# Hybrid decoder step: five late GpSimd transfers, the softplus and one early weight split moved to other places in their engines' order

## What was changed

Three moves. GpSimd's five transfers (mask, retention gains, the sample's mask and gains, the retention state; 256, 256, 64, 64 and 256 KB) wait for half step 28 in place of 24. The softplus, a chain of small VectorE operations, goes from after half step 25's pieces to just ahead of the query norm in half step 11. In the early part the first weight piece of the second unit (kvC) is split ahead of the last pair of squares; the sums of squares are turned at half step 4 in place of 3 and evacuated at 5 in place of 4, the sample's scale comes ahead of the first scales on GpSimd, and the turn of the scales `r012` goes behind the key transposes.

```diff
-FEED += [("s", KD // 2 - 1, None, -1)]
-FEED += [("w", 1, 0, 3), ("w", 1, 1, 3), ("w", 1, 2, 4), ("w", 1, 3, 4), ("t", NCH, None, 4)]
+FEED += [("w", 1, 0, -1), ("s", KD // 2 - 1, None, -1)]
+FEED += [("w", 1, 1, 3), ("w", 1, 2, 4), ("w", 1, 3, 4), ("t", NCH, None, 4)]
 # TensorE, side(hs)
-                if hs == 3:
+                if hs == 4:
                     turn_sums()
                 if hs == 10:
-                    turn_scales("r012", (0, 1, 2))
                     pe.wait_ge(*xb_read(0, H - 1))
                     pe.wait_ge(S_["kn_set"], 1)
...
                     pe.transpose(g1[:, 0:P], kn_s[:], ident[:]).then_inc(S_["kcs_turned"], 1)
+                    turn_scales("r012", (0, 1, 2))
 # ScalarE, side(hs)
-                if hs == 4:
+                if hs == 5:
                     evacuate_turn("s567", col(SS + 5, 3), tr[:, 0:3])
-                if hs == 5:
                     act.wait_ge(S_["raw_read"], sample_ready("kvC"))
 # VectorE, side(hs)
                 if hs == 11:
+                    softplus()
                     dve.wait_ge(S_["q_pow"], 1)
 # VectorE, after_pieces(hs)
-                if hs == 25:
-                    softplus()
 # GpSimd
+            sample_scale()
             first_scales()
-            sample_scale()
...
-            pool.wait_ge(S_["hs_done"], XB_DONE)
+            pool.wait_ge(S_["hs_done"], HS_KV + 2)
             pool.dma_start(mask[:], io["c_mask"]).then_inc(S_["ret_in"], 16)
             pool.dma_start(ret_g[:], io["ret_g"].partition_broadcast(P)).then_inc(S_["ret_in"], 16)
             pool.dma_start(mask_s[:], io["c_mask_s"]).then_inc(S_["ret_in"], 16)
             pool.dma_start(ret_g_s[:], io["ret_g_s"]).then_inc(S_["ret_in"], 16)
             pool.dma_start(s0[:], io["state_ret"]).then_inc(S_["s0_in"], 16)
```

## The program it belongs to

```python
h = _rmsnorm(x, norm_g)
proj = jnp.einsum('btd,de->bte', h, w_in)
qa, ka, va, ga, xb, gb, qc, kc, vc, gc = jnp.split(proj, SPLIT_IDX, axis=-1)
oa, s_new = _retention(qa, ka, va, s0)                       # chunks of 128 tokens
oa = _rmsnorm(oa, ret_g)
ob, h_new, conv_new = _rglru(xb, conv_buf, h0, pos0, ...)    # width-4 conv, gates, scan
qc = _rmsnorm(qc, q_g); kc = _rmsnorm(kc, k_g)
oc, k_new, v_new = _swa(qc, kc, vc, ..., sinks)              # window of 128 keys, sink logit
mixed = jnp.concatenate([oa * silu(ga), ob * silu(gb), oc * silu(gc)], axis=-1)
y = x + jnp.einsum('bte,ed->btd', mixed, w_out)
# in _rglru:
log_a = -LRU_C * r * jax.nn.softplus(-lam)                   # lam: 512 values
```

## Where the time went without the edit

| | |
|---|---|
| median of 3 runs | 261.53 us |
| the profiled execution, its own time | 262.56 us |
| its span, slowest core (core 2) | 260.8 us |
| spans of cores 0 to 7 | 256.9, 259.9, 260.8, 257.8, 259.1, 257.7, 258.0, 259.4 us |
| granted TensorE clock | 0.992 on core 2, 0.999 on core 1, 1.0 on the others |
| TensorE busy (core 2) | 250.9 us, 96% |
| VectorE, ScalarE, GpSimd busy | 147.2, 145.8, 31.4 us |

### One profiled run, no edit

The page is one execution under the profiler, slowest core; times in us unless marked ns, Lnnn a source line. Parts: engine busy times, 40 slices in busy tenths (PEclk is TensorE's granted clock), DMA queues, the critical chain, the costliest instruction groups (busy, mean ns, idle before and its releaser), DMA issues.

```text
span 260.8 us, 4647 instructions; the slowest of 8 cores (256.9 to 260.8 us)
## 1 busy us (share of the span) xinstructions
PE 250.9 (96%) x1812; PEld 211.8 (81%) x1812; DVE 147.2 (56%) x321; ACT 145.8 (56%) x284; POOL 31.4 (12%) x71
## 2 busy tenths in 40 slices
PE   5999999999999999979997999999999999999995
PEld 4999787999899989957765787576887768889985
DVE  1797686529565993508903489365199926700301
ACT  3796567992376223327299974697943799213000
POOL 3001200893000000400001002000000000000000
PEclk9999999999999999997999999999999999999999
DMA  6999599968992569599650002002020202104652
GB/s 166 304 321 314 170 278 336 319 248 221 282 270 96 161 185 293 128 286 282 232 197 0 0 3 80 0 0 83 0 80 0 84 1 80 45 0 161 163 204 83
DMA packets 12134, 40.13 MB, mean 154 GB/s; under 512 B 1648, under 2 KB 2304, under 8 KB 12112
## 3 DMA queue, kind: packets, MB, share of 16 engines
q1 hardware_dynamic: 10752, 36.54, 45.0%
q0 software_dynamic: 928, 2.76, 4.1%
q10 hardware_dynamic: 432, 0.54, 0.6%
HBM read 38.36 MB, written 1.73 MB: 154 GB/s over the span
## 4 chain that ended last, share of the span: by engine, by line
PE 77%; DMA 8%; ACT 5%; DVE 5%; POOL 2%; issue 1%; ACTq 0%; POOLq 0%
PE product L546 12%; PE product L547 12%; PE product L548 12%; PE gate L919 5%; DMA raw<-in_w_units 3%; PE sample L635 3%; PE sample L546 3%; PE gate L781 3%; PE state L794 3%; PE product L576 3%; DMA raw<-in_w_out 3%; DVE w L1289 3%; PE sample L547 2%; PE sample L548 2%; DMA slices<-in_first_slice 2%; PE product L919 2%
## 5 line engine op out<-in xcount | busy, mean ns | idle before, releaser
L546 PE MATMUL product<-w,xr_hi 128*128 128x512 f32 x120 | 49.7, 414 | 0.0
L547 PE MATMUL product<-w,xr_hi 128*128 128x512 f32 x120 | 48.0, 400 | 0.0
L548 PE MATMUL product<-w,xr_lo 128*128 128x512 f32 x120 | 47.8, 398 | 0.0
L1000 ACT ACTIVATE w<-raw,ng 128x512 fp32r<-128x512 f32 x48 | 31.1, 715 | 20.8 <-DMA raw<-in_w_units 17.6
L1289 DVE SCALAR_TENSOR_TENSOR w<-raw,ng,w 128x512 fp32r<-128x512 f32 x48 | 33.1, 748 | 16.0 <-ACT w L1000 16.0
L546 PEld LDWEIGHTS product<-w,xr_hi 128*128 128x128 f32 x120 | 23.0, 192 | 9.3 <-issue 4.2
L548 PEld LDWEIGHTS product<-w,xr_lo 128*128 128x128 f32 x120 | 23.0, 192 | 5.4
L547 PEld LDWEIGHTS product<-w,xr_hi 128*128 128x128 f32 x120 | 22.9, 191 | 4.4
L546 PE MATMUL product<-xr_hi,w 128*128 128x384 f32 (+1 forms) x64 | 20.2, 316 | 0.0
L547 PE MATMUL product<-xr_lo,w 128*128 128x384 f32 (+1 forms) x64 | 19.8, 309 | 0.0
L548 PE MATMUL product<-xr_hi,w 128*128 128x384 f32 (+1 forms) x64 | 19.7, 308 | 0.0
(11 more groups left out here) (307 smaller groups left out, 482.2 us busy)
## 6 DMA issues: line engine op xcount, KB each, us to landing
raw<-in_w_units SPq DMA_DIRECT2D x32, 512.0 KB, 7.6
raw<-in_w_out SPq DMA_DIRECT2D x12, 512.0 KB, 3.3
raw<-in_x_T SPq DMA_DIRECT2D x10, 512.0 KB, 8.5
slices<-in_slices SPq DMA_DIRECT2D x7, 448.0 KB, 9.7
raw<-in_x_rows SPq DMA_DIRECT2D x4, 512.0 KB, 7.0
x_res<-in_x_res SPq DMA_DIRECT2D x1, 528.0 KB, 8.3
next_rows<-in_x_rows SPq DMA_DIRECT2D x1, 512.0 KB, 10.3
bias<-in_c_bias POOLq DMA_DIRECT2D x1, 512.0 KB, 5.4
```

The lines of the kernel that those rows point to most:

```text
L546: pe.matmul(out, a_hi, b_hi, start=first, stop=False)
L547: pe.matmul(out, a_hi, b_lo, start=False, stop=False)
L548: return pe.matmul(out, a_lo, b_hi, start=False, stop=last)
L1000: ins = act.activation(w_part(a, 0)[:, k, :], src[:, kk * GW:(kk + 1) * GW], ACT.Copy, scale=ng[:, k:k + 1])
```

## A guess before measuring

TensorE, busy 96% of the span, bounds the kernel. Core 2 gains 1.9 + 2 + 1.7, about 5.6 us, core 1 1.7 + 1.1 + some 0.5 = 3.3 us, ending near 256.6 us of span; forecast 257.8 us, from 256.0 to 259.8.

## Timing with the edit

The edit saved 1.7% of the run time.

The kernel after takes 257.19 us, the median of 4 runs (257.04 to 257.36). Beside it the kernel before took 261.53 us, the median of 3 runs. The ratio of the two is 0.983, 95% interval 0.981 to 0.9855: 1.7% faster, some 4.3 us. The profiled execution of the kernel after took 257.04 us; its spans by core lie between 254.2 and 255.2 us, where before they lay between 256.9 and 260.8 us.

A forecast was written before the change was run, and what follows sets the result against it.

The forecast's parts named there:

- Where to look: TensorE's few waits around the first key unit: 1.9 us for weights and 1.7 us for gates on core 2, 1.1 us on core 1.
- The transfers: GpSimd's five, in front of the key unit's last weights: moving them wins core 2 its 1.9 us wait and some 2 us of clock.
- The softplus as a gain of its own: Taking its 5 us off VectorE before the key row scaling nearly ends the 1.7 us and 1.1 us waits on every core.
- the early reordering: Early part, where TensorE already has no wait: frees ScalarE but pays nothing, perhaps 0.2 us at the turned scales.
- The softplus' new place: In a 4.77 us VectorE wait for GpSimd: about 5.4 us of chain delays the query norm 0.6 to 1 us, met with slack.
- The way to the other side: Later query norm holds back a conv-input bank read wanted at 62 us, clock is lost, early scales come late: 262.5 us.
- The sum: Core 2 gains about 5.6 us, core 1 only 3.3 us; core 1 then sets the end near 256.6 us of span.

## Afterwards

### Why the prediction was right, and where its reasons were not

The forecast was 257.8 us, from 256.0 to 259.8, and faster with chance 0.90; 257.19 us was measured. The direction and the size hold. The main cause is the move of GpSimd's five transfers: with it alone the mean span of a core falls from 258.4 to 254.7 us, as far as with the whole change. The kernel's time, set by its slowest core, is then 258.12 us, ratio 0.989 (0.984 to 0.994); with everything but the softplus' move it is 256.60 us, ratio 0.981 (0.978 to 0.984), beside 0.983 (0.981 to 0.9855) for the whole change.

- **Where to look: right.** TensorE is busy 96% of the span, so only its few waits could be won, and they lay around the first key unit. The forecast named a late load of weights on some cores and late VectorE and ScalarE results on all. These waits are gone or down to 0.3 us, and with them the low granted clock behind the longest: on core 2 it was 0.60 from 116 to 120 us before, after 1.9 us of waiting, and is 1.0 throughout after the change. 0.60 is a mean between the two levels, 1.2 and 2.4 GHz; matmuls of 512 columns started 0.42 us apart at the lower one and 0.23 us at the higher. The Trainium skill, "TensorE: Matmul & The Clock Gate", Part 1, says that the default is the throttled clock and that activity releases it; the trace agrees in so far as the fall came behind the idle stretch.

- **The transfers: right in kind, priced a little low, credited with far too little.** They were priced at 3 us of the memory's time, 896 KB at the profile page's 282 to 286 GB/s. GpSimd's queue took 3.3 to 4.8 us of the 16 DMA engines' time, 4.0 in the mean of the cores, and with the transfers alone moved ScalarE got the key unit's last weights 3.2 to 4.9 us earlier, 3.9 in the mean. What failed is the credit: the prediction gave them only the wait for weights on core 2, 1.9 us, and its clock, some 2 us, and nothing on a core without such a wait. Such a core, core 0, went from 256.9 to 253.6 us with them alone moved. They start at 121 us now, not near 124 as forecast, and still land in time: the mask is read at 137.7 us. Weights issued from 104 to 112 us landed 6.3 to 9.8 us after issue (medians of the eight cores), and 3.9 to 5.1 us once the transfers had gone. With transfers and softplus moved and 384 of the 896 KB put back the mean is 5.15 us, between 7.15 us with all in front and 4.35 us with none. The Trainium skill, "DMA: Bandwidth & Descriptors", section "Issuing engines are not separate DMA queues", says that transfers of all issuing engines run on the same 16 DMA engines and interleave; by that rule GpSimd's inputs and SyncE's weights share their time, and the trace agrees: on core 2 they took 47.5% and 15.5% of it between 104 and 112 us.

- **The softplus as a gain of its own, 1.7 us at the gates and 1.1 us at the value split on every core: this step failed.** The prediction took VectorE's lateness as the softplus' cost. But VectorE stood waiting for the key unit's last weights before it began the softplus, 7.8 us on core 0 and 8.9 us on core 2. Nor were the value splits ready behind it, as the prediction had it: on core 2 ScalarE made the high parts that they need only from 118.49 to 124.96 us, while the softplus ended at 124.04 us. With the transfers alone moved the last weights came earlier, the softplus started at 112.31 us in place of 115.56 us on core 0, and everything behind it moved up by as much. The wait for the value split vanished on the seven cores that had one, and the gates' fell to 0.4 to 0.8 us, also on cores that had not waited for weights before. The late weights and the softplus lay one behind the other in one chain; whichever goes frees most of what TensorE waited for. With the softplus alone moved the kernel takes 259.62 us, ratio 0.995 (0.992 to 0.998), and the mean span of a core falls by 2.5 us. On top of the transfers' move it is worth nothing: 254.6 us with both against 254.7 us. Beside the early reordering as well it costs: the whole change has 254.7 us, and 254.1 us with the softplus put back.

- **The softplus' new place: its delay was near, the slack behind it wrong.** Ahead of the query norm it was to delay that norm by 0.6 to 1 us, met by TensorE with slack. The norm came 1.16 us later, between two cores that had left the first unit at the same time, and TensorE did meet it with slack. But VectorE's read of a conv-input bank behind it, which stood in the prediction only as the way to a slower kernel, makes TensorE wait 0.7 us on every core. Part of that is the turned scales' later place: with the early part as before, and transfers and softplus moved, the wait is 0.3 us or less, and a wait of 0.2 to 0.5 us at the scales, which the change removes, is back. The way to the other side was thus real, but 0.7 us against some 5 us of gains. Its other half, early scales that come late, did not happen.

- **The early reordering pays next to nothing: right.** The forecast was perhaps 0.2 us at the turned scales. Alone it gives a ratio of 1.001 (0.998 to 1.003); the wait there, 0.2 to 0.3 us, is gone, and the mean span of a core is 258.0 us in place of 258.4. With the softplus moved too that is lost again at the bank read: without the early reordering the kernel takes 257.09 us.

- **The sum: right by terms that make up for each other.** Core 1 was to set the end, as it lagged and had only 3.3 us to win. Its lag was no property of the core: its last matmuls of the first unit started at 24.8 us, those of the other seven between 21.7 and 23.3 us. In the profiles of other variants other cores are as late (24.6 and 25.1 us on cores 0 and 6, 24.9 us on core 2), and none is in that of the kernel after (23.3 us at most). The end came where the forecast had it because the transfers, credited with too little, and the softplus, credited with what was theirs, share one chain: the prediction counted the chain's waits once each, under the wrong name. That the size came out is in part luck.

### What to carry to other kernels

A wait that the profile puts down to an engine is not yet that engine's cost: look at what it waited for just before. If its chain began with a late transfer, the transfer is the cause and the work behind it merely passes the lateness on; two fixes on one chain then do not add. Price small inputs by the DMA engines' time that their queue takes, here 4.0 us, rather than by their bytes at the mean rate, here 3 us; the weights behind them came 3.9 us later. Put them where the loads beside them are not yet wanted and their own reader still has time. And where the slowest core sets the time, compare the spans of all cores too: they showed that the two gains don't add, where the times seemed to say that they do.

### What the runs showed of the hardware

- Between 104 and 112 us transfers issued by GpSimd ran at 172 to 261 GB/s on the eight cores, SyncE's 512 KB loads beside them at 268 to 407 GB/s; all cores together 215 against 331. Core 2 has the widest gap, 182 GB/s (0.69 MB in 3.8 us) against 363 GB/s (0.45 MB in 1.24 us). With only three of the five in that place (64, 64 and 256 KB) GpSimd's queue went at 219 to 307 GB/s, 267 for all cores. So no fixed rate goes with that queue; the inputs had rows of 512 B to 2 KB and one was a broadcast read, and what makes the difference was not separated.
- Taking 896 KB away from in front of weights of 512 KB each brought the last of them to ScalarE 3.2 us earlier on core 0 and 4.7 us earlier on core 2 (111.21 us in place of 115.95 us), 3.9 us in the mean of the eight, where 896 KB at 282 to 336 GB/s are 2.7 to 3.3 us.
- The first unit's last products start anywhere between 21.7 and 25.1 us, and which core is latest changes from profile to profile. With the softplus alone moved the latest core (25.1 us) was also the slowest of its run (258.6 us). How much of the spread from run to run this makes isn't shown, as only one run of each kernel has a trace.
